# A two-layer streaming encoder trunk on 8 cores: squares summed by fours on GpSimd, and whole-row steps in the mixed block

**Trace summary.** One profiled execution on the slowest core, in us unless ns is written; L12 is line 12 of the kernel. 1 busy time (PEld: TensorE's weight loads), 2 busy tenths in 40 slices (PEclk: granted clock), 3 DMA queues, 4 the chain that ended last, 5 costly groups with the idle time before them and its releaser, 6 DMA issues.

```text
span 4785.9 us, 80949 instructions; the slowest of 8 cores (4757.2 to 4785.9 us)
## 1 busy us (share of the span) xinstructions
PE 4722.0 (99%) x31648; PEld 3095.1 (65%) x31648; DVE 1784.1 (37%) x3300; ACT 842.1 (18%) x2005; POOL 430.4 (9%) x655
## 2 busy tenths in 40 slices
PE   8999999999999999999999999999999999999998
PEld 4666666666666666666666666666666666566665
DVE  3323333263333543233327333354323332733334
ACT  1021101251101202210125010121220011510102
POOL 1110000020000011000002000001100000200000
PEclk8899999999999999999999999999999999999999
DMA  9667877468666795666545856579556554486663
GB/s 176 97 95 119 133 112 112 71 104 143 114 113 122 145 190 97 113 117 113 109 79 102 144 109 114 111 144 198 106 100 122 113 109 88 71 132 111 113 111 80
DMA packets 86402, 556.93 MB, mean 116 GB/s; under 512 B 9488, under 2 KB 17808, under 8 KB 24592
## 3 DMA queue, kind: packets, MB, share of 16 engines
q0 software_dynamic: 69840, 505.51, 62.8%
q1 hardware_dynamic: 16192, 46.26, 3.1%
HBM read 1039.72 MB, written 17.48 MB: 221 GB/s over the span
## 4 chain that ended last, share of the span: by engine, by line
PE 96%; DVE 2%; DMA 1%; issue 1%; ACT 1%; POOL 0%; SPq 0%; DVEq 0%; ACTq 0%; POOLq 0%
PE ps L373 87%; PE ps L408 7%; PE ps L435 1%; DMA x<-xin 1%; DVE mix L731 0%; DVE mix L715 0%; DVE r L632 0%; DVE rt L686 0%; DMA mix<-xin 0%; POOL x L805 0%; DVE st L710 0%; ACT sq L459 0%; DVE x L754 0%; DVE mix L748 0%; ACT z L468 0%
## 5 line engine op out<-in xcount | busy, mean ns | idle before, releaser
L373 PE MATMUL ps<-z,slab 128*128 128x350 bf16 (+2 forms) x16896 | 2553.6, 314 | 13.5 <-ACT z L468 12.0
L373 PEld LDWEIGHTS ps<-z,slab 128*128 128x128 bf16 x16896 | 1661.1, 98 | 889.7 <-issue 20.1
L373 PE MATMUL ps<-scr,slab 128*128 128x350 bf16 (+2 forms) x11520 | 1730.1, 311 | 0.0
L373 PEld LDWEIGHTS ps<-scr,slab 128*128 128x128 bf16 x11520 | 1123.1, 98 | 578.7 <-issue 0.5
L593 DVE TENSOR_TENSOR x<-ps,x 128x350 f32<-128x350 f32 (+1 forms) x1488 | 773.7, 521 | 1161.4 <-PE ps L373 963.7
L686 DVE SCALAR_TENSOR_TENSOR rt<-ps,r 128x350 f32<-128x350 f32 (+2 forms) x768 | 397.7, 520 | 1296.3 <-PE ps L373 1295.2
L524 ACT ACTIVATE scr<-rt 128x350 bf16<-128x350 f32 (+2 forms) x768 | 378.0, 494 | 2728.8 <-DVE rt L686 2726.0
L769 POOL DMA_DIRECT2D slab<-w_all x480 | 256.0, 534 | 3813.2 <-PE ps L373 3381.8
L408 PE MATMUL ps<-scr,slab 128*128 128x350 bf16 (+1 forms) x2304 | 364.3, 312 | 0.0
L408 PEld LDWEIGHTS ps<-scr,slab 128*128 128x128 bf16 x2304 | 224.4, 98 | 116.5
L459 ACT ACTIVATE sq<-x 128x350 bf16<-128x350 f32 x416 | 196.9, 482 | 166.2 <-DVE x L593 145.5
(11 more groups left out here) (43 smaller groups left out, 518.9 us busy)
## 6 DMA issues: line engine op xcount, KB each, us to landing
slab<-w_all POOLq DMA_DIRECT2D x480, 1024.0 KB, 10.3
x<-xin SPq DMA_DIRECT2D x24, 700.0 KB, 34.3
y_out<-x SPq DMA_DIRECT2D x24, 700.0 KB, 13.9
mix<-xin SPq DMA_DIRECT2D x32, 350.0 KB, 7.9
pslab<-w_pool POOLq DMA_DIRECT2D x4, 512.0 KB, 18.2
state_out<-st SPq DMA_DIRECT2D x1, 272.0 KB, 2.1
cvs<-cvec SPq DMA_DIRECT2D x1, 72.0 KB, 2.5
zhb<-hist POOLq DMA_DIRECT2D x1, 60.0 KB, 22.2
```

The lines of the kernel that those rows point to most:

```text
L373: inst = e.matmul(ps[:, b, a:b1], view[:, k, j * 128:(j + 1) * 128], rhs[:, k, s * W + a:s * W + b1], start=k == 0, stop=k == nk - 1)
```

**Starting point.**

| | before |
|---|---|
| time, median of 3 runs | 4763.22 us (4762.23 to 4764.86) |
| profiled execution: time; span of its slowest core (7) | 4787.43 us; 4785.9 us |
| spans of the other cores | 4757.2 to 4784.9 us |
| busy, core 7: PE, VectorE, ScalarE, GpSimd | 4722.0, 1784.1, 842.1, 430.4 us |
| chain of waits, core 7: PE, DVE, DMA | 96%, 2%, 1% |

**Computes.**

```python
def rmsnorm(x, g):
    r = lax.rsqrt(jnp.mean(x * x, axis=-1, keepdims=True) + EPS)
    return x * r * g

def pool_mixer(z, hist, pos0, pool_w, pool_scale):      # per 512-channel group, window w = 2, 4, 8, 16
    z_ext = concatenate([hist, z], axis=1)              # 15 earlier rows
    pooled = (sum of the last w rows of z_ext) / min(pos + 1, w) - z
    return (pooled @ pool_w[group]) * pool_scale, z_ext[:, -15:]

def trunk(x, ...):
    for i in range(2):
        x = x + mixer[i](rmsnorm(x, mix_norm[i]))       # 0: gated short convolution, 1: pool_mixer
        x = x + sqrelu_mlp(rmsnorm(x, ffn_norm[i]))     # relu(z @ w1)**2 @ w2, 2048 -> 8192 -> 2048
    return rmsnorm(x, final_norm), conv_state, pool_state
```

**Modification.** For the norms 1 and 4, and for norm 0 of the second and third pass, GpSimd adds the squares by fours: two adds into an f32 partial sum per half (in the sixth part of the buffer mix), the third back into the bf16 buffer of the fourth square, and one matmul with ones for each four. Norms 2 and 3, and norm 0 of the first pass, keep one matmul for each square. The partial sums take the place of one of the 6 staging buffers, so NXS is 5; the lag of norm 0's matmuls goes from 3 tiles to 7; a square waits for the add or the matmul that read its buffer last. In the mixed block one running sum and one difference cover both streams (the columns between the streams are computed too, and not used), and the pool state of all 16 chunks is made in two pairs of instructions instead of two for each chunk.

```diff
--- before.py
+++ after.py
@@ -17,7 +17,7 @@
 EPS = 1e-6
 WINDOWS = (2, 4, 8, 16)
 P, T, W = 3, 700, 350
-NB, NMAIN, NSQ, NRT, NQ, NXS = 8, 6, 8, 3, 3, 6
+NB, NMAIN, NSQ, NRT, NQ, NXS = 8, 6, 8, 3, 3, 5
 ZLAG = 2
 LATE = 3
 NSLAB = 160
@@ -49,6 +49,11 @@
             for k, (a, n) in enumerate(SEGS[p]) if a < c1 and c0 < a + n]
 
 
+def in_fours(p, i):
+
+    return i in (1, 4) or i == 0 and p > 0
+
+
 def make_items():
 
 
@@ -72,12 +77,15 @@
 
     def flush(i, s):
 
-        for d in [d for d in due if d[1][0] in ("ss", "rc") and d[1][2:4] == (i, s)]:
+        for d in [d for d in due if d[1][0] in ("sa", "ss", "rc") and d[1][2:4] == (i, s)]:
             due.remove(d)
             put(d[1])
 
     def summed(p, i, s, m, lag):
-        later(lag, ("ss", p, i, s, m))
+        if in_fours(p, i) and m % 4 > 0:
+            later(0, ("sa", p, i, s, m))
+        if not in_fours(p, i) or m % 4 == 3:
+            later(lag, ("ss", p, i, s, m))
         if m == KC - 1:
             later(lag + 2, ("rc", p, i, s))
 
@@ -165,7 +173,7 @@
                         elif p < P - 1:
                             for b in range(2):
                                 put(("z0", p + 1, n, b))
-                                summed(p + 1, 0, b, n, 3)
+                                summed(p + 1, 0, b, n, 7)
                     continue
                 for m in range(KC):
                     tile(("ff", p, l, NG - 1, m, s))
@@ -278,6 +286,7 @@
 
         mix = sb("mix", [128, 6 * UW], F32)
         cs, ub, cv = ([mix[:, (2 * a + j) * UW:(2 * a + j + 1) * UW] for j in range(2)] for a in range(3))
+        sqa = [mix[:, 5 * UW + s * W:5 * UW + (s + 1) * W] for s in range(2)]
         xs = [mix[:, i * UW:i * UW + T] for i in range(NXS)]
         qb = [mix[:, i * QW:(i + 1) * QW] for i in range(NQ)]
         sm = [mix[:, NQ * QW + i * SW:NQ * QW + (i + 1) * SW] for i in range(2)]
@@ -427,13 +436,14 @@
                     tick(inst, ("mm",) + it)
                 elif kind == "ss":
                     _, p, i, s, m = it
-                    if m == 0:
+                    first = 3 if in_fours(p, i) else 0
+                    if m == first:
                         if ("ss", s) in users:
                             eng.wait_ge(*at.get(("rs",) + users["ss", s], (act_done, 0)))
                         users["ss", s] = (p, i, s)
-                    eng.wait_ge(*at.get(("sq", p, i, m, s), (act_done, 0)))
+                    eng.wait_ge(*at.get(("sa", p, i, s, m), at.get(("sq", p, i, m, s), (act_done, 0))))
                     tick(e.matmul(ps[:, 6 + s, :W], ones[:, :], sq[slot.get((p, i, m, s), 0)][:, :],
-                                  start=m == 0, stop=m == KC - 1), ("ss", p, i, s, m))
+                                  start=m == first, stop=m == KC - 1), ("ss", p, i, s, m))
 
 
         def scalar(eng, e):
@@ -453,7 +463,11 @@
                 nonlocal nsq
                 b = nsq % NSQ
                 if b in squared:
-                    eng.wait_ge(*at.get(("ss",) + squared[b], (mm_done, 0)))
+                    p0, i0, s0, m0 = squared[b]
+                    if not in_fours(p0, i0) or m0 % 4 == 3:
+                        eng.wait_ge(*at.get(("ss", p0, i0, s0, m0), (mm_done, 0)))
+                    else:
+                        eng.wait_ge(*at.get(("sa", p0, i0, s0, max(m0, 4 * (m0 // 4) + 1)), (pool_done, 0)))
                 squared[b], slot[p, i, m, s] = (p, i, s, m), b
                 nsq += 1
                 tick(e.activation(out=sq[b][:, :], in_=src, func=AF.Square), ("sq", p, i, m, s))
@@ -705,11 +719,14 @@
                         for c, n, k, o in parts:
                             tick(e.memset(q[:, o - QH:o - POOL_HIST], 0.0))
                     eng.wait_ge(*at.get(("r", p, 2, s), (dve_done, 0)))
-                    if p == P - 1 and s == 1:
+                    if (p, m, s) == (P - 1, 0, 1):
+                        gains = cvs[:, G_MIX1 * KC:(G_MIX1 + 1) * KC].unsqueeze(2).to_broadcast([128, KC, POOL_HIST])
                         for to, c in ((2 * CONV_HIST, SAMP0), (2 * CONV_HIST + POOL_HIST, SAMP0 + NS)):
-                            tick(e.scalar_tensor_tensor(out=st[:, m, to:to + POOL_HIST], in0=x[:, s, m, c - s * W - POOL_HIST:c - s * W],
-                                                        scalar=gv(G_MIX1, m), in1=r[:, c - POOL_HIST:c],
-                                                        op0=ALU.mult, op1=ALU.mult), ("pool state", m))
+                            part, last = st[:, :, to:to + POOL_HIST], slice(c - POOL_HIST, c)
+                            tick(e.tensor_tensor(out=part, in0=x[:, s, :, c - s * W - POOL_HIST:c - s * W], in1=gains, op=ALU.mult))
+                            eng.wait_ge(dve_done, done)
+                            tick(e.tensor_tensor(out=part, in0=part, op=ALU.mult,
+                                                 in1=r[:, last].unsqueeze(1).to_broadcast([128, KC, POOL_HIST])), ("pool state",))
                     eng.wait_ge(*at.get(("mm",) + it, (mm_done, 0)))
                     for c, n, k, o in parts:
                         tick(e.scalar_tensor_tensor(out=q[:, o:o + n], in0=ps[:, bank.get(it, 0), c - s * W:c - s * W + n],
@@ -726,10 +743,10 @@
                         tick(e.tensor_tensor(out=sums[:, QH:end], in0=q[:, QH - 1:end - 1], in1=q[:, QH:end], op=ALU.subtract),
                              ("diff", p, m, s))
                     else:
-                        for c, n, k, o in parts:
-                            a = o - POOL_HIST
-                            tick(e.tensor_tensor_scan(out=sums[:, a:o + n], data0=q[:, a:o + n], data1=q[:, a - w:o + n - w],
-                                                      initial=0.0, op0=ALU.add, op1=ALU.subtract))
+
+                        a = QH - POOL_HIST
+                        tick(e.tensor_tensor_scan(out=sums[:, a:end], data0=q[:, a:end], data1=q[:, a - w:end - w],
+                                                  initial=0.0, op0=ALU.add, op1=ALU.subtract))
                     if p == 0 and s == 0:
                         a = QH + HALO
                         new = slice(a, a + POOL_HIST)
@@ -744,9 +761,8 @@
                                                         op0=ALU.mult, op1=ALU.add), ("diff", p, m, s))
                     if g > 0:
                         eng.wait_ge(dve_done, done)
-                        for c, n, k, o in parts:
-                            tick(e.scalar_tensor_tensor(out=sums[:, o:o + n], in0=sums[:, o:o + n], scalar=1.0 / w,
-                                                        in1=q[:, o:o + n], op0=ALU.mult, op1=ALU.subtract), ("diff", p, m, s))
+                        tick(e.scalar_tensor_tensor(out=sums[:, QH:end], in0=sums[:, QH:end], scalar=1.0 / w,
+                                                    in1=q[:, QH:end], op0=ALU.mult, op1=ALU.subtract), ("diff", p, m, s))
                     summed[m, s] = at.get(("x", p, 3, m, s), (pool_done, 0))
                 elif kind == "fin" and not on_pool(it):
                     _, p, m, s = it
@@ -757,6 +773,7 @@
 
         def gpsimd(eng, e):
             done = 0
+            last = {}
 
             def tick(inst, *names):
                 nonlocal done
@@ -786,6 +803,18 @@
                 load(n)
             for it in ITEMS:
                 kind, p = it[0], it[1]
+                if kind == "sa":
+                    _, p, i, s, m = it
+                    a, b = sq[slot.get((p, i, m - 1, s), 0)][:, :], sq[slot.get((p, i, m, s), 0)][:, :]
+                    eng.wait_ge(*at.get(("sq", p, i, m, s), (act_done, 0)))
+                    eng.wait_ge(pool_done, last.get(s, 0))
+                    if i == 1:
+                        eng.wait_ge(*at.get(("y", p, KC - 1, 1), (dve_done, 0)))
+                    else:
+                        eng.wait_ge(*at.get(("x", p - (i == 0), 3, KC - 1, 1), (pool_done, 0)))
+                    tick(e.tensor_tensor(out=b if m % 4 == 3 else sqa[s], in0=a if m % 4 == 1 else sqa[s], in1=b,
+                                         op=ALU.add), it)
+                    last[s] = done
                 if kind in ("in", "wo", "h", "f", "ff"):
                     for n in (slab_of(it)[0] - 4, slab_of(it)[0]):
                         if it == SLAB_LAST.get(n) and n + NB < P * NSLAB:
@@ -834,7 +863,7 @@
                         e.dma_start(out=xs[m % NXS].rearrange("p (s w) -> p s w", s=2), in_=xin[p + 1][:, :, m, :]).then_inc(xs_in[m % NXS], 16)
                 if p == P - 1:
                     eng.wait_ge(*at.get(("u read", P - 1, KC // 2 - 1, 1), (act_done, 0)))
-                    eng.wait_ge(*at.get(("pool state", KC - 1), (dve_done, 0)))
+                    eng.wait_ge(*at.get(("pool state",), (dve_done, 0)))
                     e.dma_start(out=state_out, in_=st[:, :, :]).then_inc(state_sent, 16)
                 for s in range(2):
                     for q in range(4):
```

**Effect.** About level: a run takes 0.38% less time than it did.

The kernel takes 4746.52 us (median of six executions; four of them 4743.66 to 4747.52) beside 4764.23 us of before (four of six 4762.23 to 4764.86). The ratio is 0.9962, with a 95% interval of 0.9944 to 0.9979: faster by 0.4%, some 18 us.

What follows compares the result with a forecast made beforehand. The prediction took TensorE to bound 96% of the chain of waits. Its terms, 28.5 + 6 - 6 - 1, gave about 28 us less, 4735 us, with 4722 to 4750 us in 8 of 10 cases.

Steps and rivals of the forecast that it cites:

- 192 matmuls less: Output projection: taking norms by fours removes 192 matmuls with ones from TensorE's queue, 0.15 us each, 28.5 us less.
- The mixed block gives 6 us on TensorE's path: Mixed block: cheaper pool state, scans and differences save VectorE about 11 us, 6 of them counted on TensorE's path.
- VectorE stands for a late input load at norm 0: Norm 0 of the next pass: VectorE waits until a delayed chunk lands, costing 3 us in each of two passes.
- the forecast's mechanism: Norm 0: 8 square buffers, matmuls lagging 7 tiles; square 7 waits, load 12 waits for it, VectorE stands; 3 us each pass.
- The end gets one add longer: End of the last norm: one more GpSimd add before the finish, 1 us lost.
- The rival on the slower side: Norm 0 stages: GpSimd's adds take 1.7 us, fall some 14 us behind; about 4765 us; no separate chance, slower overall 0.04.

**Why the prediction was right in direction and short on one loss.**

The kernel got faster because TensorE, busy 99% of the span, has 192 matmuls less, at 0.146 us each some 28 us, and waits 5 to 6 us less in the mixed block. It got 18 us faster rather than the forecast 28 because one core of each neighbouring pair ended 12 to 15 us after the other, 7 to 9 us of it through waits for weights, and the clock's fall with them, at the start of the second and third pass. With the store of a pass's output held back these waits went, and the time fell from between 4743.7 and 4747.5 us to between 4733.7 and 4737.1 us. The measured 4746.5 us lie within the forecast range of 4722 to 4750 us, near its end.

- *192 matmuls less, 28.5 us (at 0.15 us it would be 28.8).* Right. Each pass's output projection, with 24 matmuls fewer between the two loads that bound the measured stretch, fell from 132.9 to 129.4 us, which is 0.146 us a matmul. Where GpSimd's adds for norm 0 were cut to 16 columns, the stage that takes norm 0 of the third pass fell from 64.2 to 59.0 us with 38 matmuls fewer, which is 0.137 us each.
- *The mixed block gives 6 us on TensorE's path.* Right for the waits, which fell by 5 to 6 us, and too low for the block. With this part alone its stretch went from 430.2 to 423.1 us on core 0, and by 7 to 11 us over the cores; the whole change shows 7 to 10. The rest is about what the granted clock gave, which was 0.984 to 0.992 in the stretch before and 0.992 to 0.996 after.
- *VectorE stands for a late input load at norm 0, 3 us in each of two passes.* The place was right and the price a little low, the mechanism mostly wrong. GpSimd's adds hold up VectorE's scaled copies: 0.40 us each before, 0.69 us in the mean with the change, 0.40 us again with the adds cut to 16 columns. That gave back 3 to 6 us at the first boundary between passes and 2 to 4 us at the second. VectorE's waits for input loads, which the forecast blamed, grew to over 4 us in that run while the stage got shorter. TensorE waited 0.4 us there on six cores; on core 0, where VectorE stood 6.2 us for one load, it waited 1.7 us, so the forecast's mechanism exists and is the smaller part.
- The Trainium skill has this rule (SBUF — State Buffer, "Who interferes with whom"): a VectorE operation of one tensor and a scalar, in its fast mode, and a GpSimd instruction cannot use their shared ports at once, and whichever comes second waits for the whole instruction. The trace agrees: the pair of copies ends 0.2 us after GpSimd's pair of adds, and VectorE's addition of PSUM to SBUF keeps its 0.49 us beside them, as the Trainium skill has it for one SBUF input. That the copies ran in that mode is not recorded in the trace. The forecast counted the adds as GpSimd's time alone.
- *The end gets one add longer, 1 us.* Right: from the last weight load to the end core 0 went from 95.1 to 92.8 us, 2.3 us less, where 24 matmuls at 0.146 us would give 3.5.
- *What the sum left out:* the start of a pass. With the change half of the cores wait 1 to 4 us for a weight slab there, and the clock falls to its lower level with the longer waits: core 0 took 126.4 and 129.9 us for stretches that its neighbour did in 123.6 us each, 9.1 us lost. With the store of the pass's output held back, every core took 123.6 us, no core waited, and the slowest undisturbed span fell from 4745.6 to 4734.9 us. In the kernel before one core waited 1.9 us in all for slabs and another 0.4; holding the store back took these waits away too, but the spans moved no more than they do between executions. The rest between neighbours lies mostly in the stages of norm 0 and the mixed block, where core 0 took 3.2 and 1.7 us more than core 1.
- That the times without these waits come so close to the forecast's 4735 us is partly luck: the mixed block gave 1 to 5 us more than counted, and the stages of norm 0 cost 6 to 9 us instead of 6. A wait of 1.3 us of TensorE for an add at the first boundary, told below, was not counted either.
- Why these loads got later with the change is only partly shown. By each core's own time it is the core of a pair that comes later that waits: at the first load of weights for the last pass core 0 is 7.4 us behind core 1. With GpSimd's adds cut to 16 columns, that lag was 2.3 us and core 0's wait 0.3 us; so the stages of norm 0 feed this loss too. The lag does not set the size alone, since in that run core 6, 3.2 us behind core 7, still waited 2.4 us. That the lag itself causes it, by the neighbour's traffic, was argued from that and not tried, and the traces do not show that two neighbours start at the same moment. The Trainium skill (HBM Reference, "Specifications (TRN2)") says that the two cores of a pair share a memory's bandwidth, about 358 GB/s for each when both stream. The trace does not show that limit reached, nor an uneven share: from 3160 to 3200 us each of the eight cores moved 189 to 195 GB/s. So the unequal landing times of neighbours, 30.2 and 35.4 us, stay unexplained, and no run here had one core alone.
- The rival on the slower side, GpSimd's adds taking twice as long, 1.7 us, did not come: an add took 0.86 us, as long as the neighbouring float add in the profile before.

**What to carry to other kernels.**

Before work moves to GpSimd, look at what VectorE does beside it: here its scaled copies from SBUF took 0.69 us instead of 0.40 beside GpSimd's adds, and it showed as a longer instruction, not as a wait. Where the DMA engines are busy all the time and a stage gets shorter, look for the first load that is needed behind it and for writes that can go later. And where the metric is the slowest core, look at all cores: the profile of a good one showed the full 28 us.

**What the runs showed of the hardware that was not expected.**

- Neighbouring cores with the same program and DMA engines busy all the time do not get the same load equally fast, though they move bytes at the same rate (189 to 195 GB/s on all eight from 3160 to 3200 us): the two loads issued at the same point of the program took a median of 35.4 us on one and 30.2 us on the other, and the slower role stayed with the same core at both pass starts. It does not belong to a core: by the spans, core 0 was the later of its pair in two executions of this kernel and core 1 in two others.
- A wait of 3.5 us for weights cost 6.3 us, since the granted clock fell to the lower of its two levels for 6.8 us with it (0.83 in the mean of 20 us). Waits of 1.2 to 2.7 us at the other pass start went without such a fall.
- GpSimd's queue can pause between two weight loads that wait for the same tile: 2.4 us between the loads at 1584.48 and 1587.44 us on core 0, and 2.4 us in the kernel before too, where the profile names nothing that it waited for. With the adds behind it in the same queue it now reached TensorE, which waited 1.3 us for an add at the first pass boundary on every core, also where norm 0's adds were cut to 16 columns.
